# Differential attention in a hybrid decoder step: a copy of the output bank before the normalisation, and a later turn of a cached-key maximum

**Profile.** How to read it: one execution, slowest core, us unless ns; L and a number is a source line. 1 busy time by engine, 2 the same in 40 slices (tenths; PEclk the granted TensorE clock), 3 DMA queues, 4 the chain that set the end, 5 groups by cost and what they waited for, 6 DMA issues and landing times.

```text
span 2079.0 us, 31713 instructions
## 1 busy us (share of the span) xinstructions
PE 1920.0 (92%) x9642; PEld 1191.7 (57%) x9642; DVE 1586.9 (76%) x3416; ACT 551.8 (27%) x1322; POOL 231.2 (11%) x448
## 2 busy tenths in 40 slices
PE   7999999988988899996779999999999999999887
PEld 4445455544544455454457776677767777677543
DVE  3688777777776777777567888888888887988852
ACT  2333333333443444544401111111111111111100
POOL 1000122211111111111140000000000000000020
PEclk9999999999999999998899999999999999999978
DMA  6454566644434434446364555555556654565564
GB/s 239 144 164 146 179 208 198 198 147 157 152 132 152 137 112 142 171 153 218 124 237 144 179 185 174 193 188 180 167 172 194 192 186 161 176 195 172 172 237 123
DMA packets 166687, 358.69 MB, mean 173 GB/s; under 512 B 21188, under 2 KB 26068, under 8 KB 166528
## 3 DMA queue, kind: packets, MB, share of 16 engines
q1 hardware_dynamic: 132112, 241.46, 36.1%
q0 software_dynamic: 34416, 115.29, 16.9%
HBM read 324.62 MB, written 32.05 MB: 172 GB/s over the span
## 4 chain that ended last, share of the span: by engine, by line
PE 76%; DVE 15%; ACT 4%; issue 3%; DMA 1%; SPq 0%; DVEq 0%; ACTq 0%
PE PS L739 20%; PE PT L413 18%; PE PS L810 9%; PE PS L458 5%; PE PO L482 5%; PE PD L516 5%; PE PT L467 3%; DVE sc L1362 3%; DVE Kt L1357 2%; PE PS L849 2%; DVE negm L1378 1%; PE PS L643 1%; ACT Pr L1029 1%; DVE Pr L1409 1%; PE PO L871 1%
## 5 line engine op out<-in xcount | busy, mean ns | idle before, releaser
L413 PE MATMUL PT<-W,xT 128*128 128x512 f32 x960 | 437.8, 604 | 1.4 <-ACT xT L992 1.4
L1357 DVE TENSOR_TENSOR Kt<-Kt,qb 128x1024 f32<-128x1024 f32 x256 | 311.8, 1218 | 15.4 <-DMA Kt<-in_cache_k_dram 15.0
L1362 DVE TENSOR_REDUCE sc<-Kt 128x16 f32<-128x1024 f32 x256 | 312.1, 1219 | 8.0
L739 PE MATMUL PS<-W,normw 128*128 128x256 f32 x1024 | 304.6, 379 | 0.0
L413 PEld LDWEIGHTS PT<-W,xT 128*128 128x128 f32 x960 | 180.1, 196 | 195.8 <-issue 193.8
L810 PE MATMUL PS<-region 128*128 128x512 f32 x512 | 233.4, 599 | 3.8 <-ACT region L1222 3.8
L739 PEld LDWEIGHTS PS<-W,normw 128*128 128x128 f32 x1024 | 194.6, 190 | 26.4
L1029 ACT ACTIVATE Pr<-PS,negm 128x512 f32<-128x512 f32 (+7 forms) x192 | 165.3, 864 | 158.7 <-DVE negm L1376 141.2
L482 PE MATMUL PO<-region,PTs 128*128 128x128 f32 x1088 | 154.0, 295 | 34.2 <-issue 32.6
L482 PEld LDWEIGHTS PO<-region,PTs 128*128 128x128 f32 x1088 | 142.2, 206 | 49.4 <-issue 36.3
L1944 POOL DMA_DIRECT2D Vt<-in_cache_v_dram x192 | 103.5, 539 | 513.9 <-PE PD L516 470.8
(11 more groups left out here) (377 smaller groups left out, 2384.4 us busy)
## 6 DMA issues: line engine op xcount, KB each, us to landing
Kt<-in_cache_k_dram SPq DMA_DIRECT2D x512, 256.0 KB, 2.9
Vt<-in_cache_v_dram POOLq DMA_DIRECT2D x192, 256.0 KB, 4.0
Vt<-in_cache_v_dram SPq DMA_DIRECT2D x136, 256.0 KB, 3.4
PTs<-in_cache_v_dram SPq DMA_DIRECT2D x64, 256.0 KB, 4.6
W<-in_w_in_dram SPq DMA_DIRECT2D x4, 2048.0 KB, 18.8
xT_scratch<-xT POOLq DMA_DIRECT2D x16, 512.0 KB, 3.5
W<-in_w_in_dram POOLq DMA_DIRECT2D x4, 2048.0 KB, 12.3
Pr<-in_cache_v_dram SPq DMA_DIRECT2D x32, 256.0 KB, 4.6
```

The costliest lines, as they stand in the source:

```text
L413: mm = pe.matmul(Pj, xT[:, c, :], W[:, b, c, :], start=(c == 0), stop=(c == DC - 1))
L739: mm = pe.matmul(PS[:, BANK[b], a], rowsx, W[:, b, c, a], start=(c == 0 and a.start == 0), stop=(c == DC - 1), skip_group_check=True)
L1357: link(ve.tensor_tensor(kp, kp, qb[:, :].unsqueeze(1).to_broadcast([P, 2, G]), ALU.mult))
L1362: ve.tensor_reduce(sc[:, g % 2, bass.ds(r16, 2), :].rearrange("p a c -> p (a c)"), kp.rearrange("p a (c d) -> p (a c) d", d=64), X, ALU.ad ...
```

**Old kernel.**

| | us |
|---|---|
| three runs, median (lowest to highest) | 2080.3 (2077.77 to 2082.77) |
| the profiled execution, its own time | 2080.61 |
| its span, first to last instruction | 2079.0 |
| PE busy in the span | 1920.0 (92%) |
| DVE busy | 1586.9 (76%) |
| ACT busy | 551.8 (27%) |
| mean granted clock of TensorE | 0.965 |

**Reference program.**

```
q, k, v, gate = split(rms_norm(h) @ w_in)          # 4 heads; q and k hold two halves of 64, v has 128
s1, s2 = causal(q1 k1^T / 8), causal(q2 k2^T / 8)
o   = (softmax(s1) - lam * softmax(s2)) @ v         # per head, 128 wide
o   = rms_norm(o, subln_w) * (1 - lam0) * silu(gate)
out = concat(recurrent, o) @ w_out
```

**Patch.** ACT gets a function `copy_o(t)`: it waits until `oh` is free, until the tile's last `values` is done, and copies the whole bank `PO` (128x512) into `oh`. It stands behind `square_o` of the last head: at the end of a tile with one piece, and within the next tile, between the two exponents of piece 1 of head 0, behind tiles with two pieces (tiles 8 to 14). PE's first `values` of a tile waits for this copy (`o_copied`) and no longer for `normed`. `norm_a` waits for `o_copied`, scales `oh` in place, and stands behind the row maximum of the second head (`row_max(t, 1, 0)`), where it stood behind `join` of the first.

At openings with `g >= 2` (tiles 8 and 12) PE does `a_max` behind `scores(t, 0, 1)` and `a_max_spread` at the start of the next filler, where they stood behind the two halves of a projection ahead of these scores; the DVE does `a_subtract` behind `weights(t, 0)`, where it stood ahead of `row_max(t, 0, 1)`.

```diff
@@ PE, values
                 if (h, c, b) == (0, 0, 0):
-                    need(pe, normed, t)
+                    need(pe, o_copied, t)
@@ PE, filler
                     project_a(j, 1, 0)
-                    if opens:
+                    if opens and g < 2:
                         a_max(g)
                     project_a(j, 1, 1)
-                    if opens:
+                    if opens and g < 2:
                         a_max_spread(g)
                 elif (h, half) == (0, 1):
+                    if opens and g >= 2:
+                        a_max_spread(g)
@@ PE, loop over heads, tiles with two pieces
                         if late:
                             lead(*late)
                         scores(t, h, 1)
+                        if h == 0 and t % 4 == 0:
+                            a_max(t // 4)
                         if late:
                             rest(*late)
@@ PE, behind the last tile
                 if b == 0:
-                    pe.wait_ge(normed, NT)
+                    pe.wait_ge(o_copied, NT)
@@ ACT
                     if two and c == 1 and s == 0 and h == 0 and t > FIRST_TWO:
                         square_o(t - 1, H - 1)
+                        copy_o(t - 1)
+            def copy_o(t):
+                if t:
+                    act.wait_ge(y_st, 16 * t)
+                else:
+                    act.wait_ge(k_st, 32)
+                act.wait_ge(pv_done, BLOCK[last_block(t, H - 1)] + 1)
+                act.activation(oh[:, :], PO[:, :], ACT.Copy).then_inc(o_copied, 1)
                     if len(cuts(t)) == 1:
                         square_o(t, h)
+                        if h == H - 1:
+                            copy_o(t)
             square_o(NT - 1, H - 1)
+            copy_o(NT - 1)
@@ DVE, norm_a
-                if t:
-                    ve.wait_ge(y_st, 16 * t)
-                else:
-                    ve.wait_ge(k_st, 32)
+                ve.wait_ge(o_copied, t + 1)
-                    last = ve.scalar_tensor_tensor(out=oh[:, a], in0=PO[:, a], scalar=rs[:, h:h + 1], in1=gw[:, t % 2, a],
+                    last = ve.scalar_tensor_tensor(out=oh[:, a], in0=oh[:, a], scalar=rs[:, h:h + 1], in1=gw[:, t % 2, a],
@@ DVE, loop over heads, two pieces
-                        if h == 0 and opens:
-                            a_subtract(g)
                         row_max(t, h, 1)
                         weights(t, h)
+                        if h == 0 and opens:
+                            a_subtract(g)
                         join(t, h, 0)
                         join(t, h, 1)
-                        if h == 0:
-                            norm_a(t - 1)
@@ DVE, loop over heads, one piece
-                        if h == 0 and t:
-                            norm_a(t - 1)
@@ DVE, both
                     if after_h:
                         row_max(*after_h)
+                    if h == 0 and t:
+                        norm_a(t - 1)
```

More of the change, by code:

```diff
@@ L323, in build @@
         a_done = sem("a_done"); pv_done = sem("pv_done"); sq_done = sem("sq_done"); normed = sem("normed")
-        th_a = sem("th_a"); y_st = sem("y_st")
+        th_a = sem("th_a"); y_st = sem("y_st"); o_copied = sem("o_copied")
         tl_full = sem("tl_full"); tl_max = sem("tl_max"); tl_exp = sem("tl_exp"); tl_o = sem("tl_o")
```

**Effect.** Run time went down by 1.8%.

The changed kernel takes 2040.87 us (median of 4 runs, 2039.59 to 2048.77), the kernel before 2080.57 on the same chip (4 runs, 2077.77 to 2082.77). The ratio is 0.982, with a 95% interval of 0.9803 to 0.9838. The forecast was 2042.0 with a range of 2033 to 2057. The profiled execution took 2040.43 us, its span is 2038.8: 40.2 us under the span before. Two executions that took more than twice the usual time (4296.56 us in run 2, 6753.78 of the kernel before beside it) are left out.

A forecast was written before the change was run, and what follows sets the result against it. PE was taken to fill both stages, with 90 us of standing and half-clock time to win in the first. Terms summed to 40.2 us, less 2 for clock falls: 2080.6 - 38.2, about 2042 us, range 2033 to 2057.

The forecast's parts named there:

- tiles 1 to 3: Gaps ahead of the first `values`, 1.09 us in the first tile, go: 2.9 us gained in all three.
- tile 4: Gap of 3.53 us goes with the `PTs` copy covered, clock worth 1.7, less 0.5 for the DVE: 4.7 us gained.
- tile 8: Gap 3.52 less 0.7 gives 2.8, less 1.05 for the late opening: 1.8 us gained.
- tiles 9, 10, 11: Gap and slow clock removed, less the copy and 0.45 (tile 9) for DVE lateness: 4.5, 4.1 and 4.3 us gained.
- tile 12: Gap 2.85, clock 2.5, late opening 2.6, less copy 0.6 and DVE lateness 2: 5.3 us gained.
- tiles 13, 14: Gap 3.0 plus clock 2.5, less copy 0.6 and 0.5 for scores waiting on exponents: 4.4 us gained each.
- tile 15: PE's wait for head 1's row maximum shortens by the norm chain's 3.5 us; the copy is covered.
- behind it: Behind the last tile, first cached `values` wait 1 us less for the norm, 0.6 of copy added: 0.3 us gained.
- clock falls that stay, tiles 9 to 11: Even chance in each of three tiles that PE's clock still falls, 1.3 us a fall: 2 us taken off.
- The gap, the clock, the copy: Tile 9: gap 3.66 falls to 0.7, full clock returns 2.6 us; the copy costs 0.6 in tiles 9 to 14.
- The second rival: The DVE bounds head 1 in tiles 8 to 15, 2 to 2.5 us back in each: 2060 us; chance 0.10.
- What costs nothing: Scalings from SBUF (352 against 345 ns), POOL's later `oh` store and the copy's wait for the store before: no cost.

The follow-up runs named there:

- run 2: The kernel before with only the late openings (PE's `a_max` and `a_max_spread`, the DVE's `a_subtract`): 2078.18 us, ratio 0.9987.
- run 5: The kernel before with three extra, unused PE matmuls in each gap of tiles 4 and 8 to 14: 2076.27 us, ratio 0.9986.
- run 8: The changed kernel with the copy of tiles 8 to 14 moved from between two exponents to where ACT waits for PE's transposes: 2036.49 us, ratio 0.9799.
- run 3: The changed kernel with `norm_a` left where it stood, behind the join of head 0: 2071.42 us, ratio 0.9947.
- run 1: The changed kernel with the openings as before, so the copy and the late norm alone: 2043.48 us, ratio 0.9824.
- run 6: The changed kernel with one extra 1.2 us DVE reduce ahead of head 1's piece 1 row maximum in tiles 9 to 14: 2047.4 us, ratio 0.9856.
- run 9: The kernel of run 8 with only tile 12's late opening kept; tile 8 opens as before: 2036.1 us, ratio 0.9788.
- run 10: The kernel of run 9 with the four scalings behind the third head's row maximum and POOL's store behind the next value pages: 2037.19 us, ratio 0.9793.
- run 4: The kernel before with seven (tiles 4, 8 to 11) or five (12 to 14) extra PE matmuls in the gaps: 2085.31 us, ratio 1.0024.

**Why the prediction was right, step by step.**

Gains by tile, from the two profiled executions:

| step of the prediction | predicted | measured |
|---|---|---|
| tiles 1 to 3 | 2.9 | 2.4 |
| tile 4 | 4.7 | 4.7 |
| tile 8 | 1.8 | 0.6 |
| tiles 9, 10, 11 | 4.5, 4.1, 4.3 | 4.8, 4.2, 4.4 |
| tile 12 | 5.3 | 4.7 |
| tiles 13, 14 | 4.4, 4.4 | 4.4, 4.6 |
| tile 15 | 3.5 | 4.9 |
| behind it | 0.3 | 2.1 |
| clock falls that stay, tiles 9 to 11 | -2 | 0 |
| start, second stage | 0 | -2.9, +1.3 |

**The gap, the clock, the copy.** All three sizes of tile 9 came out: 3.66 to 0.69, 2.04 and 5.35 to 1.16 and 3.60, and the copy, 0.5 for 0.6. Run 5 shows the clock's 2.6 by itself in that tile, run 8 the copy. Run 3 shows what the prediction didn't say clearly enough: the copy alone takes the gaps away but earns about a quarter; it is the free place for the norm that makes it pay.

**The falls that stay.** I took 2 us off for falls in tiles 9 to 11, an even chance in each at 1.3 us. None stayed there in the changed kernel's execution, and that is luck. PE's gaps ahead of these `values` are the same in runs 1, 3 and 6 (1.11 to 1.15, then 0.98, then 0.69), and there the clock fell in tile 11, in all three, and in tiles 10 and 11: with the changed kernel's own, six of twelve. In runs 1 and 6 a fall took 1.1 to 1.4 us. So the term was right, and the rule I had argued against (the Trainium skill, TensorE: Matmul & The Clock Gate, "Why this matters for your kernels": no long idle gaps) isn't borne out here in the form that all falls go with the gaps. In runs 8 to 10, where the first gap is 0.63 to 0.66 again, none of nine fell.

**Tile 8.** The clock falls here in every version but that of run 4, where seven matmuls filled the gap:

```profile
430.37 1.70 PE L458 MATMUL PS<-region,Q 64*128 64x512 f32 x4 [1.34 <-ACT Pr L1033]
...
433.05 1.09 PE L467 MATMUL PT<-ident,Pr 128*128 128x128 f32 x4 [0.98 <-DVE Pr L1426]
...
434.82 2.08 PE L482 MATMUL PO<-region,PTs 128*128 128x128 f32 x8 [0.69 <-ACT PTs L1054]
```

The gap shrank as predicted, 3.52 to 0.69, and the late opening cost 0.7 where I had charged 1.05. The mis-sized term is the clock, which the sum for this tile leaves out. The slow stretch did not stay as it was but grew by 2 us: the transposes take 1.09 where they took 0.63, and the half projection 5.6 where it took 4.1, both to the start of what follows. 0.4 us came back where PE no longer waits for exponents. With the same code run 6 gained 2.3 in this tile, so 1.8 lies within what its clock does from one execution to the next.

**Tile 12.** The opening was charged at +2.6 and is worth 3.4 alone (run 2) and 3.3 beside the copy. Part of that is a slip in the prediction's sum: 711.45 - 2.92 + 3.6 + 0.6 + 1.6 is 714.3 and not 714.7. The 1.5 us of the slow head 1 hide it in the total. The 2 us charged for the DVE show as PE's wait ahead of head 1's scores, 1.96. The transpose of the maximum waits for nothing, as foretold:

```profile
695.53 0.27 PE L538 MATMUL PT<-ident,mpart 128*8 128x128 f32 x1
...
712.73 0.28 PE L453 MATMUL PS<-causal,identb 128*128 128x128 bf16 x2 [1.96 <-ACT Pr L1033]
```

**Tile 15 and the end.** These are the terms that were too small, 3.8 for 7.0. The chain at the end, before and then after:

```profile
1029.99 0.66 PE L709 MATMUL PT<-ident,Pr 128*128 128x128 f32 x4 [1.65 <-DVE oh L1428]
1030.58 1.66 PE L565 MATMUL PO<-region,PTs 128*32 128x128 f32 x32
1032.17 1.12 PE L709 MATMUL PT<-ident,Pr 128*128 128x128 f32 x4
1033.21 1.60 PE L565 MATMUL PO<-region,PTs 128*32 128x128 f32 x32
...
1040.42 0.70 PE L739 MATMUL PS<-W,xbuf 128*128 128x256 f32 x2 [0.77 <-DVE oX L1650]
```

```profile
992.70 0.63 PE L713 MATMUL PT<-ident,Pr 128*128 128x128 f32 x4 [0.73 <-issue]
993.26 1.08 PE L565 MATMUL PO<-region,PTs 128*32 128x128 f32 x32
994.27 0.66 PE L713 MATMUL PT<-ident,Pr 128*128 128x128 f32 x4
994.86 1.08 PE L565 MATMUL PO<-region,PTs 128*32 128x128 f32 x32
...
1001.55 0.70 PE L743 MATMUL PS<-W,xbuf 128*128 128x256 f32 x2 [0.77 <-DVE oX L1662]
```

The wait is 0.92 shorter, as the prediction had it, and the copy ahead of it costs 0.4: PE's wait for the exponents at its start went from 1.71 to 2.13. What was left out is the clock: the work behind the wait, 1.66, 1.12 and 1.60 us, takes 1.08, 0.66 and 1.08, 1.6 us less.

Tile 15 is the same story. Its chain of row maxima and exponents comes 3.1 us earlier, where the prediction had 3.5 and took the copy as covered; it is not, and PE's wait ahead of the scores of head 1 grew from 1.18 to 1.67. The other 1.7 is clock again, in head 2, before and then after:

```profile
986.27 0.29 PE L453 MATMUL PS<-causal,identb 128*128 128x128 bf16 x2 [3.37 <-ACT Pr L1029]
986.49 3.68 PE L458 MATMUL PS<-region,Q 64*128 64x512 f32 x8
```

```profile
951.26 0.28 PE L453 MATMUL PS<-causal,identb 128*128 128x128 bf16 x2 [1.73 <-ACT Pr L1033]
951.48 1.99 PE L458 MATMUL PS<-region,Q 64*128 64x512 f32 x8
```

The exponents did not come sooner behind the turn ahead of them: both are 35.0 us earlier than before. PE's wait is shorter because its own scores ahead of it ran slow this time (3.45 us where they took 1.99), and behind the shorter wait the clock was up. Runs 1, 6, 8 and 9 show the same 1.7 and 1.99, and run 2 the 3.37 and 3.68 of the kernel before. But run 5, with the norm where it was, shows 1.73 and 1.99 too, so this part is not the late norm's own; why the clock holds there stays open.

**The DVE.** The second rival, that it becomes the bound, was one step away: run 6 shows that in tile 9 1.2 us more of its work pass into the time in full. The 0.45 that I charged for its lateness at the row maximum was not there: run 10 puts that maximum on time and tiles 9 to 14 gain nothing. What tiles 10 and 11 pay in its place is a new wait of 0.23 and 0.35 us for the exponents of head 1.

**What costs nothing.** The scalings take 347 ns in the mean out of SBUF against 345 out of PSUM. The Trainium skill (VectorE: DVE Perf Modes, "The TRN2 errata"), by which SBUF would be faster, isn't borne out by this form of instruction. POOL's value pages still wait 390 us for PE.

So the mechanism was right, and the total is closer than the terms by luck, with errors that cancel: tile 8 and the start took 4.1 us that were not foreseen, the end and the falls gave 5.2. Most of these errors are PE's clock.

**What to carry to other kernels.**

An engine that waits for another only to overwrite its input is freed by the cheapest copy of that input, but the copy earns little until the slow work behind it has been moved to where its own engine waits. Put the copy where the copying engine waits too: between two exponents it cost 0.5 us in a tile, behind them nothing. When the room of an engine is used up exactly, stop: in tile 9 earlier gave nothing and 1.2 us later cost 1.2. And before a tile's difference between two profiled executions is put down to an edit, look whether the clock fell in that tile in one of them only.

**What the runs showed of the hardware.**

- The same work with the same gaps can run at either clock. In tiles 9 to 11, with gaps of 1.11 to 1.15, 0.98 and 0.69 us, it fell in six of twelve cases (the changed kernel none, run 1 one, run 3 three, run 6 two). Tile 8 ran into the lower clock in every version but one, and the slow half projection there took 3.9 to 5.6 us for the same code. In run 5 the clock fell in tile 10 just as PE had been given work in place of the gap.
- The clock over 55 to 67 us differs from one execution to the next (0.60 and 0.89 over its last 7 us) and with the start moves everything behind it, by 4.1 us between the runs furthest apart (8 and 2). Differences of that size between single profiled executions of this kernel mean nothing until the start is taken off.
- A float32 matmul of 128x512 stands as two records of 0.43 us.
